# The second layer norm moves into the experts' block, and SyncE waits for the scatters

## The chip, the core and the metric

The kernel runs on one core of a Trainium2 chip. Its engines are TensorE (PE, with its weight loads as PEld), VectorE (DVE), ScalarE (ACT), GpSimd (POOL) and SyncE (SP), each with its own instruction stream; they wait for one another by semaphores. SP, ACT and POOL issue DMA transfers ("SPq" and so on are what an engine's sequencer does itself). The metric is the time of one execution in device microseconds (us); smaller is better.

## What is computed

One layer of an encoder with post-norm, on 1024 + 512 tokens of 1024 features, all in float32:

```python
h = LN1(ALPHA*x + Mixer(x));  x = LN2(ALPHA*h + HierMoE(h))

def _layer_norm(x, g, b):
    mu = jnp.mean(xf, axis=-1, keepdims=True)
    var = jnp.mean(jnp.square(xf - mu), axis=-1, keepdims=True)
    return (xf - mu) * lax.rsqrt(var + LN_EPS) * g + b
```

The mixer is a neighbourhood attention beside a short convolution. HierMoE routes each token to 2 of 32 experts (top-1 of 4 groups, then top-2 of 8), each `silu(x @ w_gate) * (x @ w_up) @ w_down` with 512 hidden features, and adds the two weighted results. The change touches the last step, LN2, alone.

## The kernel before

The program is a row of blocks: projections (line 119), mixer (454), routing (1257; POOL issues four small DMAs in it), experts (1489) and `combine` (1763; POOL issues none). The profile names a block by the line of its `with`. A block gives each engine its own stream. At its end every engine executes a DRAIN, POOL collects a semaphore from the others and lets them all go (two EVENT_SEMAPHORE of POOL, one of each of the others); only then does any engine start on the next block.

**The experts' block** works through blocks of 128 (token, expert) pairs. Their number is known only at run time (`used`), so `rounds` (line 1522) runs a loop over the largest possible number, 56, and skips the body of those that are not used; in this run 36 are used and 20 are empty rounds, a few branches on each engine. For each used block POOL gathers the rows of `h_rows` (line 1568), PE multiplies, and POOL scatters the result (line 1585; 39 gathers and 36 scatters in this run), adding it onto `acc_rows` in HBM, which already holds ALPHA\*h, scaled. A scatter adds 16 to `y_out[0]` or `y_out[1]` when it has landed, in turn by block. SP streams the weights into `e_raw`; ACT and DVE split each 128x2048 piece into `e_hi` and `e_lo` (lines 1604 and 1655), 64 KB each in every partition. When SP is through with the weights it loads LN2's gain and offset (lines 1550, 1551) and is at the end of its stream. POOL, after its rounds, waits for all scatters and gathers (lines 1594 to 1597).

**`combine`** is LN2, on 12 row tiles of 128 tokens. The order is that of the streams: SP issues 12 loads of `c_acc` (line 1786), each with a semaphore of its own. Per tile, ACT sums the row (`total`, line 1809), DVE makes the negative mean (1830), ACT the sum of squares (`squared`, 1815), POOL the variance (`c_var`, 1798) and its power of -0.5 (`c_rstd`, 1801, with the constant `c_neg_half` from line 1794), and DVE two passes (gain, 1835, and offset, 1842). ACT runs one tile's sum ahead, DVE does the offset of a tile behind the gain of the next. SP stores each finished tile (line 1789) and waits for all stores.

Of the kernel before, what the change touches and what calls it, by code (L numbers as in the profile page):

```python
# [16 lines left out]
F32 = mybir.dt.float32  # L17
F32R = mybir.dt.float32r
# [6 lines left out]
P = 128  # L25
# [1451 lines left out]
                          start=(g == 0), stop=(g == NP - 1)).then_inc(hots_used, 1)  # L1477


def experts(nc, a, h_rows, acc_rows, ident, r, raw, raw_in, ahead):  # L1480

# [5 lines left out]
    with ExitStack() as ctx:  # L1489
        sb = lambda n, s, d=F32: ctx.enter_context(nc.sbuf_tensor(n, s, d))  # L1490
        sem = lambda n: ctx.enter_context(nc.semaphore(n))
        hi, lo = sb("e_hi", [P, GU + DN, 2048], F32R), sb("e_lo", [P, GU + DN, 2048], F32R)
        xg = sb("e_xg", [P, 2, D])
        index = sb("e_index", [P, 2], I32)
        out_index = sb("e_out_index", [P, 2], I32)
# [17 lines left out]
        ht_ok = sem("e_ht_ok")  # L1513
        h_hi_ok, h_lo_ok = sem("e_h_hi_ok"), sem("e_h_lo_ok")
        y_ok = [sem("e_y0_ok"), sem("e_y1_ok")]
        block = ctx.enter_context(nc.Block())

        def plan(eng, name, b, top=NEXP - 1):
# [16 lines left out]
        def _(sp):  # L1535
# [14 lines left out]
            sp.dma_start(ahead["ln_g"][:, :], a["ln"][2:3, :].broadcast_to([P, D])).then_inc(ahead["ln_in"], 16)  # L1550
            sp.dma_start(ahead["ln_b"][:, :], a["ln"][3:4, :].broadcast_to([P, D])).then_inc(ahead["ln_in"], 16)

        @block.gpsimd
        def _(pool):
            for s in (gate_ok, hid_ok, ht_ok, *x_lo_ok, xt_ok, h_lo_ok, *y_ok):
                pool.sem_inc(s, 1)

            def gather(b, i, s):

                copied, turned, last = pool.to_reg(b + 1), pool.to_reg(b), pool.to_reg(i * 16 + 16)  # L1560
                pool.wait_ge(x_lo_ok[0], 1)
                if not isinstance(b, int) or b >= 2:
                    pool.wait_ge(xt_ok, turned)
                    pool.wait_ge(xg_in[s], last)
                pool.tensor_copy(index[:, s:s + 1], r["table"][:, bass.ds(b, 1)]).then_inc(index_ok, 1)
                pool.wait_ge(x_lo_ok[0], 1)
                pool.wait_ge(index_ok, copied)
                pool.indirect_dma_start(out=xg[:, s, :], out_offset=None, in_=h_rows,
                                        in_offset=bass.IndirectOffsetOnAxis(ap=index[:, s:s + 1], axis=0))\
                    .then_inc(xg_in[s], 16)  # L1570

            def body(b, i, s, more):
                gather(b + 3, i + 1 + s, 1 - s)
                halves, copied = pool.to_reg(b + 2), pool.to_reg(b + 1)
                before, last = pool.to_reg(i * 16 + 16), pool.to_reg((i + s) * 16 + 16)
                pool.wait_ge(index_ok, 1)
                pool.wait_ge(y_out[s], before)
                pool.tensor_copy(out_index[:, s:s + 1], r["dest"][:, bass.ds(b, 1)]).then_inc(dest_ok, 1)
                pool.wait_ge(index_ok, 1)
                pool.wait_ge(dest_ok, copied)  # L1580
                pool.wait_ge(y_ok[0], halves)
                pool.wait_ge(y_ok[1], halves)
                pool.wait_ge(y_out[1 - s], last)

                pool.indirect_dma_start(out=acc_rows, in_=y[:, s, :], in_offset=None, compute_op=ALU.add,  # L1585
                                        out_offset=bass.IndirectOffsetOnAxis(ap=out_index[:, s:s + 1], axis=0))\
                    .then_inc(y_out[s], 16)

            gather(0, 0, 0)
            gather(1, 0, 1)  # L1590
            gather(2, 1, 0)
            rounds(pool, body)
            n = pool.value_load(r["used"][0:1, 0:1], min_val=1, max_val=NBLK - 1)
            pool.wait_ge(y_out[0], (n + 1) // 2 * 16 + 16)
            pool.wait_ge(y_out[1], n // 2 * 16 + 16)
            pool.wait_ge(xg_in[0], (n + 4) // 2 * 16 + 16)
            pool.wait_ge(xg_in[1], (n + 3) // 2 * 16 + 16)

        @block.scalar
        def _(act):  # L1600
# [42 lines left out]
            silu(0)  # L1643
            gate_up(1)
            rounds(act, body)

        @block.vector
        def _(dve):
# [52 lines left out]
            gate_up(0)  # L1701
            gate_up(1)
            rounds(dve, body)

        @block.tensor
        def _(pe):
# [50 lines left out]
            rounds(pe, body)  # L1757


def combine(nc, acc_rows, ahead, out):  # L1760


    with ExitStack() as ctx:  # L1763
        sb = lambda n, s, d=F32: ctx.enter_context(nc.sbuf_tensor(n, s, d))
        sem = lambda n: ctx.enter_context(nc.semaphore(n))
        ln_g, ln_b, ln_in = ahead["ln_g"], ahead["ln_b"], ahead["ln_in"]
        acc, res = sb("c_acc", [P, NSUB, D]), sb("c_res", [P, NSUB, D])
        junk = sb("c_junk", [P, 4, D])
        sums, nmean, squares, var, rstd = (sb(f"c_{n}", [P, NSUB]) for n in ("sums", "nmean", "squares", "var", "rstd"))
        neg_half = sb("c_neg_half", [P, 1])  # L1770
        const_ok = sem("c_const_ok")
        rows_in = [sem(f"c_rows_in{t}") for t in range(NSUB)]
        sum_ok = sem("c_sum_ok")
        mean_ok = sem("c_mean_ok")
        square_ok = sem("c_square_ok")
        eps_ok = sem("c_eps_ok")
        rstd_ok = sem("c_rstd_ok")
        gain_ok = sem("c_gain_ok")
        done = sem("c_done")
        stored = sem("c_stored")  # L1780
        block = ctx.enter_context(nc.Block())

        @block.sync
        def _(sp):
            for t in range(NSUB):
                sp.dma_start(acc[:, t, :], acc_rows[t * P:(t + 1) * P, :]).then_inc(rows_in[t], 16)  # L1786
            for t in range(NSUB):
                sp.wait_ge(done, t + 1)
                sp.dma_start(out[t * P:(t + 1) * P, :], res[:, t, :]).then_inc(stored, 16)
            sp.wait_ge(stored, NSUB * 16)  # L1790

        @block.gpsimd
        def _(pool):
            pool.memset(neg_half[:, :], -0.5).then_inc(const_ok, 1)
            pool.wait_ge(const_ok, 1)
            for t in range(NSUB):
                pool.wait_ge(square_ok, t + 1)
                pool.tensor_scalar(var[:, t:t + 1], squares[:, t:t + 1], 1.0 / D, EPS / ALPHA ** 2, ALU.mult, ALU.add)\  # L1798
                    .then_inc(eps_ok, 1)
                pool.wait_ge(eps_ok, t + 1)  # L1800
                pool.tensor_tensor(rstd[:, t:t + 1], var[:, t:t + 1], neg_half[:, :], ALU.pow).then_inc(rstd_ok, 1)  # L1801

        @block.scalar
        def _(act):
            def total(t):
                act.wait_ge(rows_in[t], 16)
                if t > 1:
                    act.wait_ge(sum_ok, t - 1)  # L1808
                act.activation(junk[:, t % 2, :], acc[:, t, :], ACT.Copy, accum_out=sums[:, t:t + 1]).then_inc(sum_ok, 1)  # L1809

            def squared(t):
                act.wait_ge(mean_ok, t + 1)
                if t > 1:
                    act.wait_ge(square_ok, t - 1)
                act.activation(junk[:, 2 + t % 2, :], acc[:, t, :], ACT.Square, bias=nmean[:, t:t + 1],  # L1815
                               accum_out=squares[:, t:t + 1]).then_inc(square_ok, 1)

            total(0)
            for t in range(NSUB):
                if t < NSUB - 1:  # L1820
                    total(t + 1)
                squared(t)

        @block.vector
        def _(dve):
            dve.wait_ge(ln_in, 32)

            def mean(t):
                dve.wait_ge(sum_ok, t + 1)
                dve.tensor_scalar(nmean[:, t:t + 1], sums[:, t:t + 1], -1.0 / D, None, ALU.mult).then_inc(mean_ok, 1)  # L1830

            def gain(t):

                dve.wait_ge(mean_ok, t + 1)
                dve.scalar_tensor_tensor(res[:, t, :], acc[:, t, :], nmean[:, t:t + 1], ln_g[:, :],
                                         ALU.add, ALU.mult).then_inc(gain_ok, 1)

            def offset(t):

                dve.wait_ge(gain_ok, t + 1)  # L1840
                dve.wait_ge(rstd_ok, t + 1)  # L1841
                dve.scalar_tensor_tensor(res[:, t, :], res[:, t, :], rstd[:, t:t + 1], ln_b[:, :],  # L1842
                                         ALU.mult, ALU.add).then_inc(done, 1)

            mean(0)
            for t in range(NSUB):
                if t < NSUB - 1:
                    mean(t + 1)
                gain(t)
                if t:  # L1850
                    offset(t - 1)
            offset(NSUB - 1)


def encoder(nc, a, out):

    qk = nc.dram_tensor("qk", [2 * HP, P, NCOL], F32, kind="Internal").ap()
# [3 lines left out]
    with ExitStack() as ctx:  # L1861
# [20 lines left out]
        with ExitStack() as late:  # L1882
# [8 lines left out]
                "ln_in": late.enter_context(nc.semaphore("c_ln_in")),  # L1891
            }
            route(nc, a, logits, ident, r, raw, raw_in, ahead)
            experts(nc, a, h_rows, acc_rows, ident, r, raw, raw_in, ahead)
            combine(nc, acc_rows, ahead, out)


def layouts(inp):
# [52 lines left out]
```

## Time and profile before

| | us |
|---|---|
| time, median of 3 runs | 2224.86 (2221.87 to 2225.1) |
| time of the profiled execution | 2223.48 |
| its span | 2221.6 |
| last scatter issued | 2166.98 |
| first load of `c_acc` issued | 2181.36 |
| last offset of LN2 ends | 2218.53 |

Starts are counted from the beginning of the span. A row of a timeline is start, duration, engine, line, operation, out<-in, count and, in brackets, the idle time before it with what ended it. "DMA to landing" is the time from the issue of a transfer until its semaphore has all of its counts. POOL's durations contain what it waits for inside an instruction.

### The profile page before, as it was taken

The numbers are of one execution on the slowest core, as the hardware profiler recorded it, in microseconds if no ns is written. First come the engines' busy times: TensorE is split into PE (matmuls) and PEld (weight loads), VectorE is DVE, ScalarE is ACT, GpSimd is POOL, SyncE is SP. The second block draws the span as 40 slices with busy tenths as digits, with TensorE's granted clock in tenths as the row PEclk, the third lists the DMA queues.
The fourth block names the chain that finished last, engine by engine and source line by source line (L and its number), as shares of the span: only waits on it lengthen the run. The fifth ranks groups of instructions, "written<-read, shape, count | busy, mean of one in ns | idle before, by whom it ended". The sixth has DMA issues, their size and how long they took to land. (4 is left out here: it accounts for less than half of the span.)

```text
span 2221.6 us, 34590 instructions
## 1 busy us (share of the span) xinstructions
PE 2060.8 (93%) x10014; PEld 1660.6 (75%) x10015; DVE 1309.1 (59%) x1854; ACT 951.2 (43%) x1161; POOL 438.5 (20%) x539
## 2 busy tenths in 40 slices
PE   7999699999999999999999999759999999999980
PEld 6988477788877778887777888647887888888860
DVE  4440266633466663346666334478986759999845
ACT  3111133344323334432333343017775647777644
POOL 0000433300023330001231000111222322223324
PEclk9999799999999999999999999859999999999995
DMA  7331544522433442244333223258999879999966
GB/s 252 143 119 48 162 135 138 169 90 99 155 145 132 143 159 94 97 147 152 116 125 115 99 94 123 86 211 327 393 348 353 318 265 393 392 393 393 355 204 236
DMA packets 103193, 439.80 MB, mean 198 GB/s; under 512 B 20096, under 2 KB 21632, under 8 KB 77520
## 3 DMA queue, kind: packets, MB, share of 16 engines
q1 hardware_dynamic: 65536, 335.64, 39.5%
q0 software_dynamic: 33536, 89.12, 13.8%
q10 hardware_dynamic: 4064, 14.32, 1.7%
q8 instruction: 30, 0.49, 0.1%
q14 instruction: 27, 0.22, 0.0%
HBM read 391.54 MB, written 47.81 MB: 198 GB/s over the span
## 5 line engine op out<-in xcount | busy, mean ns | idle before, releaser
L1655 DVE TENSOR_TENSOR e_lo<-e_raw,e_hi 128x2048 fp32r<-128x2048 f32 x192 | 431.8, 2287 | 88.0 <-ACT e_hi L1604 81.3
L859 DVE TENSOR_TENSOR w_lo<-w_raw,w_hi 128x1024 fp32r<-128x1024 f32 (+1 forms) x167 | 195.4, 1170 | 363.7 <-ACT w_hi L705 363.4
L1604 ACT ACTIVATE e_hi<-e_raw 128x2048 fp32r<-128x2048 f32 x192 | 360.0, 1915 | 108.7 <-issue 75.8
L1081 PE MATMUL bank<-x_hi,w_hi 128*128 128x512 f32 x960 | 390.8, 407 | 11.2 <-DVE w_lo L859 11.2
L1083 PE MATMUL bank<-x_hi,w_lo 128*128 128x512 f32 x960 | 375.9, 392 | 0.0
L1082 PE MATMUL bank<-x_lo,w_hi 128*128 128x512 f32 x960 | 375.5, 391 | 0.0
L1081 PEld LDWEIGHTS bank<-x_hi,w_hi 128*128 128x128 f32 x960 | 180.8, 188 | 79.4 <-issue 44.9
L1722 PE MATMUL e_ps<-e_hi,e_x_hi 128*128 128x512 f32 x576 | 232.4, 403 | 4.6 <-DVE e_x_lo L1662 4.6
L1723 PE MATMUL e_ps<-e_lo,e_x_hi 128*128 128x512 f32 x576 | 228.7, 397 | 0.0
L1724 PE MATMUL e_ps<-e_hi,e_x_lo 128*128 128x512 f32 x576 | 228.5, 397 | 0.0
L1083 PEld LDWEIGHTS bank<-x_hi,w_lo 128*128 128x128 f32 x960 | 180.7, 188 | 39.2
L705 ACT ACTIVATE w_hi<-w_raw 128x1024 fp32r<-128x1024 f32 (+1 forms) x167 | 166.1, 994 | 95.1 <-PE bank L1083 85.6
L1082 PEld LDWEIGHTS bank<-x_lo,w_hi 128*128 128x128 f32 x960 | 181.2, 189 | 31.7
L1585 POOL DMA_INDIRECT acc_rows<-e_y,e_out_index x36 | 94.9, 2637 | 453.2 <-DVE e_y L1698 453.2
L648 POOL DMA_DIRECT2D val<-v_rows x128 | 87.7, 691 | 314.8 <-PE bank L1146 313.5
L691 POOL TENSOR_SCALAR mom<-mom 128x1 f32<-128x1 f32 x12 | 14.8, 1236 | 638.3 <-DVE mom L1028 638.3
L1722 PEld LDWEIGHTS e_ps<-e_hi,e_x_hi 128*128 128x128 f32 x576 | 109.0, 189 | 31.4 <-issue 6.2
L1724 PEld LDWEIGHTS e_ps<-e_hi,e_x_lo 128*128 128x128 f32 x576 | 108.9, 189 | 26.6
L1723 PEld LDWEIGHTS e_ps<-e_lo,e_x_hi 128*128 128x128 f32 x576 | 109.0, 189 | 24.9
L1722 PE MATMUL e_ps<-e_hi,e_h_hi 128*128 128x512 f32 x288 | 118.0, 410 | 6.9 <-DVE e_h_lo L1693 6.9
L1724 PE MATMUL e_ps<-e_hi,e_h_lo 128*128 128x512 f32 x288 | 114.7, 398 | 0.0
L1723 PE MATMUL e_ps<-e_lo,e_h_hi 128*128 128x512 f32 x288 | 114.7, 398 | 0.0
(271 smaller groups left out, 3512.4 us busy)
## 6 DMA issues: line engine op xcount, KB each, us to landing
e_raw<-in_w_e_gate SPq DMA_DIRECT2D x64, 1024.0 KB, 9.3
e_raw<-in_w_e_up SPq DMA_DIRECT2D x64, 1024.0 KB, 9.9
e_raw<-in_w_e_down SPq DMA_DIRECT2D x64, 1024.0 KB, 11.5
w_raw<-in_w_cxb SPq DMA_DIRECT2D x72, 512.0 KB, 4.0
w_raw<-in_w_gates SPq DMA_DIRECT2D x72, 512.0 KB, 3.2
qkv_edge_w<-in_w_edge SPq DMA_DIRECT2D x8, 1024.0 KB, 6.6
val<-v_rows POOLq DMA_DIRECT2D x112, 64.0 KB, 2.6
bias<-in_score_bias POOLq DMA_DIRECT2D x16, 416.0 KB, 4.2
```

Of the source, the lines that this page charges most:

```text
L648: pool.dma_start(val[0:n * KCOLS, cb, j, :], src[:, key_start(cb):key_start(cb) + KCOLS, :])\
L705: act.activation(w_hi[:, half % 2, 0:width], w_raw[:, half % 2, 0:width], ACT.Copy)\
L859: dve.tensor_tensor(w_lo[:, half % 2, 0:width], w_raw[:, half % 2, 0:width], w_hi[:, half % 2, 0:width].bitcast(F32), ALU.subtract).then_i ...
L1081: pe.matmul(ps, w_hi[:, half % 2, w], hi, start=start, stop=False)
L1082: pe.matmul(ps, w_hi[:, half % 2, w], lo, start=False, stop=False)
L1083: return pe.matmul(ps, w_lo[:, half % 2, w], hi, start=False, stop=stop)
L1585: pool.indirect_dma_start(out=acc_rows, in_=y[:, s, :], in_offset=None, compute_op=ALU.add, out_offset=bass.IndirectOffsetOnAxis(ap=out_in ...
L1604: act.activation(hi[:, slot, :], raw[:, slot, :], ACT.Copy).then_inc(hi_ok[part], 1)
L1655: dve.tensor_tensor(lo[:, slot, :], raw[:, slot, :], hi[:, slot, :].bitcast(F32), ALU.subtract)\
L1722: pe.matmul(out[:, :], left_hi[:, t], hi[:, slot, w], start=(first and j == 0), stop=False)
L1723: pe.matmul(out[:, :], left_hi[:, t], lo[:, slot, w], start=False, stop=False)
L1724: last = pe.matmul(out[:, :], left_lo[:, t], hi[:, slot, w], start=False, stop=(last_k and j == 3))
```

## The change

`combine` and its block are gone; its streams stand at the end of the experts' block, engine by engine, behind `rounds`.

- SP, after LN2's gain and offset, reads `used`, waits on `y_out[0]` and `y_out[1]` itself, by the same counts as POOL, and issues the 12 loads. POOL still waits for scatters and gathers.
- The splits `e_hi` and `e_lo` are allocated last, in a scope that closes at once, so that `c_acc` and `c_res` stand in their memory. The scratch rows `junk` are a view of two slots of `e_raw`.
- The first four tiles have a semaphore each as before; from the fifth on two tiles share one, and both wait for 32.
- POOL's constant is made by a memset of -0.25 at the block's start and an addition behind its last waits.
- The instructions of the layer norm and their order on each engine stay.

```diff
-        hi, lo = sb("e_hi", [P, GU + DN, 2048], F32R), sb("e_lo", [P, GU + DN, 2048], F32R)
...
+        with ExitStack() as weights:
+            hi, lo = (weights.enter_context(nc.sbuf_tensor(n, [P, GU + DN, 2048], F32R)) for n in ("e_hi", "e_lo"))
+
+
+        acc, res = sb("c_acc", [P, NSUB, D]), sb("c_res", [P, NSUB, D])
+        junk = raw[:, 0:2, :].rearrange("p c n -> p (c n)").rearrange("p (t n) -> p t n", t=4)
...
+        rows_in = [sem(f"c_rows_in{t}") for t in range(8)]
+        rows_in = [(rows_in[t], 16) if t < 4 else (rows_in[2 + t // 2], 32) for t in range(NSUB)]
...
             sp.dma_start(ahead["ln_b"][:, :], a["ln"][3:4, :].broadcast_to([P, D])).then_inc(ahead["ln_in"], 16)
 
+            n = sp.value_load(r["used"][0:1, 0:1], min_val=1, max_val=NBLK - 1)
+            sp.wait_ge(y_out[0], (n + 1) // 2 * 16 + 16)
+            sp.wait_ge(y_out[1], n // 2 * 16 + 16)
+            for t in range(NSUB):
+                sp.dma_start(acc[:, t, :], acc_rows[t * P:(t + 1) * P, :]).then_inc(rows_in[t][0], 16)
+            for t in range(NSUB):
+                sp.wait_ge(done, t + 1)
+                sp.dma_start(out[t * P:(t + 1) * P, :], res[:, t, :]).then_inc(stored, 16)
+            sp.wait_ge(stored, NSUB * 16)
+
         @block.gpsimd
         def _(pool):
             for s in (gate_ok, hid_ok, ht_ok, *x_lo_ok, xt_ok, h_lo_ok, *y_ok):
                 pool.sem_inc(s, 1)
+            pool.memset(quarter[:, :], -0.25).then_inc(const_ok, 1)
...
             pool.wait_ge(xg_in[1], (n + 3) // 2 * 16 + 16)
+            pool.tensor_tensor(neg_half[:, :], quarter[:, :], quarter[:, :], ALU.add).then_inc(const_ok, 1)
+            pool.wait_ge(const_ok, 2)
+            for t in range(NSUB):
+                pool.wait_ge(square_ok, t + 1)
...
             rounds(act, body)
 
+            def total(t):
+                act.wait_ge(*rows_in[t])
...
             rounds(dve, body)
+            ln_g, ln_b = ahead["ln_g"], ahead["ln_b"]
+            dve.wait_ge(ahead["ln_in"], 32)
...
-def combine(nc, acc_rows, ahead, out):
...
-            experts(nc, a, h_rows, acc_rows, ident, r, raw, raw_in, ahead)
-            combine(nc, acc_rows, ahead, out)
+            experts(nc, a, h_rows, acc_rows, ident, r, raw, raw_in, ahead, out)
```

## Rows read from the trace of the kernel before

**Rows 1.** Tail by stages: stretch, length; busy PE, PEld, DVE, ACT, POOL; clock; DMA share, GB/s.

```profile
2172.98:2181.36 8.38, 0.00 (x0) 0.00 (x0) 0.00 (x0) 0.00 (x0) 0.00 (x0) 0.50 0.00 0
2181.36:2184.93 3.57, 0.00 (x0) 0.00 (x0) 0.00 (x0) 0.00 (x0) 0.10 (x1) 0.50 0.69 250
2184.93:2218.53 33.60, 0.00 (x0) 0.00 (x0) 29.78 (x36) 26.71 (x48) 24.86 (x24) 0.50 0.82 328
```

**Rows 2.** Block's end L1489: ns min/median/max, first and last start; last, SP's waits.

```profile
L1489 SPq DRAIN  x1: 125/125/125, 2133.3 to 2133.3; - x1
L1489 ACTq DRAIN  x1: 14/14/14, 2170.7 to 2170.7; - x1
L1489 PEldq DRAIN  x1: 13/13/13, 2170.8 to 2170.8; - x1
...
L1489 POOLq DRAIN  x1: 6185/6185/6185, 2174.9 to 2174.9; - x1
L1489 DVEq DRAIN  x1: 17/17/17, 2175.1 to 2175.1; - x1
...
SPq L1489 <- PEq L1489: 47.9, 1, 47.9
```

**Rows 3.** The last scatter: its landing (line 1585, 2165 to 2175), POOL's timeline.

```profile
DMA to landing us min/median/max: 6.0/6.0/6.0
...
2166.98 1.59 POOL L1585 DMA_INDIRECT acc_rows<-e_y,e_out_index  x1 [9.91 <-DVE e_y L1698]
```

**Rows 4.** Timeline, start of the layer norm.

```profile
2188.68 0.18 POOL L1798 TENSOR_SCALAR c_var<-c_squares 128x1 f32<-128x1 f32 x1 [7.20 <-ACT c_junk L1815]
...
2191.00 1.28 DVE L1842 SCALAR_TENSOR_TENSOR c_res<-c_res,c_rstd,ln_b 128x1024 f32<-128x1024 f32 x1
...
2192.30 0.34 SPq L1789 DMA_DIRECT2D out<-c_res  x1
...
2192.91 1.04 ACT L1809 ACTIVATE c_junk<-c_acc 128x1024 f32<-128x1024 f32 x1
```

**Rows 5.** Timeline, end of the layer norm.

```profile
2212.39 0.81 POOL L1798 TENSOR_SCALAR c_var<-c_squares 128x1 f32<-128x1 f32 x1
...
2214.84 0.76 POOL L1798 TENSOR_SCALAR c_var<-c_squares 128x1 f32<-128x1 f32 x1
...
2215.68 1.47 POOL L1801 TENSOR_TENSOR c_rstd<-c_var,c_neg_half 128x1 f32<-128x1 f32 x1
```

**Rows 6.** The twelve loads, line 1786: issues and time to landing.

```profile
L1786 SPq DMA_DIRECT2D c_acc<-acc_rows x12: 331/458/1001, 2181.4 to 2187.3; - x12
...
DMA to landing us min/median/max: 3.5/9.1/13.0
```

**Rows 7.** Waits from 1476 to 1500, the experts' start: total us, times, longest.

```profile
PE e_ps L1714 <- DMA e_xg<-h_rows,e_index: 9.3, 1, 9.3
```

**Rows 8.** The instructions on `e_lo`: DVE's splits.

```profile
L1655 DVE TENSOR_TENSOR e_lo<-e_raw,e_hi x192: 2276/2284/2376, 1483.3 to 2153.7; 128x2048 fp32r<-128x2048 f32 x192
```

**Rows 9.** The end of `combine`'s block, L1763.

```profile
L1763 POOLq DRAIN  x1: 1592/1592/1592, 2215.6 to 2215.6; - x1
...
L1763 SPq DRAIN  x1: 7/7/7, 2221.3 to 2221.3; - x1
```

**Rows 10.** POOL's DRAIN of two earlier blocks; POOL's timeline before the mixer's.

```profile
L454 POOLq DRAIN  x1: 4374/4374/4374, 1426.7 to 1426.7; - x1
...
L1257 POOLq DRAIN  x1: 371/371/371, 1447.8 to 1447.8; - x1
...
1396.50 1.23 POOL L691 TENSOR_SCALAR mom<-mom 128x1 f32<-128x1 f32 x1 [218.11 <-DVE mom L1028]
...
1426.75 0.57 POOL L693 TENSOR_TENSOR mom<-mom,neg_half 128x1 f32<-128x1 f32 x1
```

**Rows 11.** POOL's timeline in the experts' loop, behind the scatter of 2151.32.

```profile
2152.34 1.50 POOL L1565 COPY e_index<-table 128x1 int32 x1
...
2156.87 0.20 POOL L1578 COPY e_out_index<-dest 128x1 int32 x1
```

More of the change, by code:

```diff
@@ L1477, in _, with experts @@
                           start=(g == 0), stop=(g == NP - 1)).then_inc(hots_used, 1)
-def experts(nc, a, h_rows, acc_rows, ident, r, raw, raw_in, ahead):
+def experts(nc, a, h_rows, acc_rows, ident, r, raw, raw_in, ahead, out):
     with ExitStack() as ctx:
@@ L1515, in experts @@
         y_ok = [sem("e_y0_ok"), sem("e_y1_ok")]
+        with ExitStack() as weights:
+            hi, lo = (weights.enter_context(nc.sbuf_tensor(n, [P, GU + DN, 2048], F32R)) for n in ("e_hi", "e_lo"))
+        acc, res = sb("c_acc", [P, NSUB, D]), sb("c_res", [P, NSUB, D])
+        junk = raw[:, 0:2, :].rearrange("p c n -> p (c n)").rearrange("p (t n) -> p t n", t=4)
+        sums, nmean, squares, var, rstd = (sb(f"c_{n}", [P, NSUB]) for n in ("sums", "nmean", "squares", "var", "rstd"))
+        quarter, neg_half = sb("c_quarter", [P, 1]), sb("c_neg_half", [P, 1])
+        const_ok = sem("c_const_ok")
+        rows_in = [sem(f"c_rows_in{t}") for t in range(8)]
+        rows_in = [(rows_in[t], 16) if t < 4 else (rows_in[2 + t // 2], 32) for t in range(NSUB)]
+        sum_ok = sem("c_sum_ok")
+        mean_ok = sem("c_mean_ok")
+        square_ok = sem("c_square_ok")
+        eps_ok = sem("c_eps_ok")
+        rstd_ok = sem("c_rstd_ok")
+        gain_ok = sem("c_gain_ok")
+        done = sem("c_done")
+        stored = sem("c_stored")
         block = ctx.enter_context(nc.Block())
@@ L1597, in _ @@
             pool.wait_ge(xg_in[1], (n + 3) // 2 * 16 + 16)
+            pool.tensor_tensor(neg_half[:, :], quarter[:, :], quarter[:, :], ALU.add).then_inc(const_ok, 1)
+            pool.wait_ge(const_ok, 2)
+            for t in range(NSUB):
+                pool.wait_ge(square_ok, t + 1)
+                pool.tensor_scalar(var[:, t:t + 1], squares[:, t:t + 1], 1.0 / D, EPS / ALPHA ** 2, ALU.mult, ALU.add)\
+                    .then_inc(eps_ok, 1)
+                pool.wait_ge(eps_ok, t + 1)
+                pool.tensor_tensor(rstd[:, t:t + 1], var[:, t:t + 1], neg_half[:, :], ALU.pow).then_inc(rstd_ok, 1)
         @block.scalar
@@ L1645, in _, with squared @@
             rounds(act, body)
+            def total(t):
+                act.wait_ge(*rows_in[t])
+                if t > 1:
+                    act.wait_ge(sum_ok, t - 1)
+                act.activation(junk[:, t % 2, :], acc[:, t, :], ACT.Copy, accum_out=sums[:, t:t + 1]).then_inc(sum_ok, 1)
+            def squared(t):
+                act.wait_ge(mean_ok, t + 1)
+                if t > 1:
+                    act.wait_ge(square_ok, t - 1)
+                act.activation(junk[:, 2 + t % 2, :], acc[:, t, :], ACT.Square, bias=nmean[:, t:t + 1],
+                               accum_out=squares[:, t:t + 1]).then_inc(square_ok, 1)
+            total(0)
+            for t in range(NSUB):
+                if t < NSUB - 1:
+                    total(t + 1)
+                squared(t)
         @block.vector
@@ L1703, in _, with mean, gain, offset @@
             rounds(dve, body)
+            ln_g, ln_b = ahead["ln_g"], ahead["ln_b"]
+            dve.wait_ge(ahead["ln_in"], 32)
+            def mean(t):
+                dve.wait_ge(sum_ok, t + 1)
+                dve.tensor_scalar(nmean[:, t:t + 1], sums[:, t:t + 1], -1.0 / D, None, ALU.mult).then_inc(mean_ok, 1)
+            def gain(t):
+                dve.wait_ge(mean_ok, t + 1)
+                dve.scalar_tensor_tensor(res[:, t, :], acc[:, t, :], nmean[:, t:t + 1], ln_g[:, :],
+                                         ALU.add, ALU.mult).then_inc(gain_ok, 1)
+            def offset(t):
+                dve.wait_ge(gain_ok, t + 1)
+                dve.wait_ge(rstd_ok, t + 1)
+                dve.scalar_tensor_tensor(res[:, t, :], res[:, t, :], rstd[:, t:t + 1], ln_b[:, :],
+                                         ALU.mult, ALU.add).then_inc(done, 1)
+            mean(0)
+            for t in range(NSUB):
+                if t < NSUB - 1:
+                    mean(t + 1)
+                gain(t)
+                if t:
+                    offset(t - 1)
+            offset(NSUB - 1)
         @block.tensor
@@ L1757, in _ @@
             rounds(pe, body)
-def combine(nc, acc_rows, ahead, out):
[L1763 to L1852, printed above, removed]
```

## The prediction

> **What bounds the kernel now.** The whole-span shares (PE busy 93%) say nothing about this change: it touches only what lies behind the last product. I therefore read the tail by stages first [rows 1]: behind the landing of the last scatter 8.38 us in which no engine computes and no DMA moves a byte, 3.57 us until the first row tile is there, 33.60 us of layer norm, and then the last store and the end. The reader should see the first row: five zeros and 0 GB/s.
>
> What fills these 8.38 us is in the rows of the block's end [rows 2, 3]. The last scatter is issued at 2166.98 and has landed 6.0 us later, at 2172.98. SP had nothing left since 2133.3; ACT and PE reached the end of the block at 2170.7 and 2170.8, DVE at 2175.1. POOL gets through its empty rounds and its four waits at 2174.9, and then its DRAIN takes 6185 ns, to 2181.12. Only then the two semaphore events follow, SP is let go, and the first load of `c_acc` is issued at 2181.36. The view of SP's waits puts these 47.9 us down to PE; the rows show that PE had been done for ten microseconds and that POOL's DRAIN was last. So of the hole, about 1.9 us are POOL's way through the empty rounds after the landing, 6.2 us are its DRAIN, and 0.2 us the barrier.
>
> In the layer norm the engines run in a fixed beat: POOL's pair of var (0.81) and rstd (1.47 us) begins every 2.45 us, 2212.39 and 2214.84 [rows 5], hardly with a gap, and DVE's 36 instructions, three a tile, fill 29.78 us, 2.48 us a tile [rows 1]. At the start, with DVE hardly at work, the same var takes POOL 0.18 us [rows 4]; so I take DVE to set the beat.
>
> **The change part by part.**
>
> *SP waits for the scatters itself.* SP is free from 2133.3 on [rows 2]; nothing stands behind its new wait but the loads and the stores. Its register load of the number of blocks lies in these 40 us. It is released by the landing at 2172.98. From a release to SP's issue the trace has 0.02 us (the first tile ends at 2191.00 + 1.28, its store is issued at 2192.30 [rows 4]); I take 0.05. The first load is issued at 2173.03 instead of 2181.36: **-8.33 us**.
>
> *Are the others there in time?* The first tile lands 3.57 us after its issue [rows 1], at 2176.60. ACT is there at 2170.7 and DVE, which needs ACT's first sum, at 2175.1 [rows 2]; POOL is through its waits at 2174.9 and is needed first at 2188.68 - 8.33 = 2180.35 [rows 4]. All of them wait for the load as now, with 1.5 us of cover for the last of them, DVE; nothing is lost. If DVE came later than its first sum, each further microsecond would count in full.
>
> *Two tiles on one semaphore from the fifth on.* The twelve tiles land 3.5 us after the first issue (2181.4) to 13.0 us after the last (2187.3), so from 2184.9 to 2200.3: 1.40 us a tile [rows 6]. The sum of tile 4 starts at 2192.91 [rows 4]; tile 5, for which it must now wait too, is there at 2184.9 + 5 x 1.40 = 2191.9. Cover 1.0 us; the later pairs have more, since the beat of 2.45 us is slower than 1.40. Without cover it would cost one tile, 1.4 us, once. I take 0.
>
> *POOL's constant.* A memset of 0.10 us (the 0.10 in the second row of [rows 1] is the like one of `c_neg_half`) now stands on POOL between the start of the experts' block and the first gather, for which PE then waits 9.3 us [rows 7]. It costs 0 to 0.2 us; I take **+0.1**. The addition that makes -0.5 runs at 2175 under the load's 3.57 us: 0.
>
> *Memory.* The weights' splits stand elsewhere and the rows of the layer norm lie in their place. The 192 splits into `e_lo` write six slots at different addresses and take 2276 ns at least and 2284 in the middle [rows 8]. No address stands out: 0. The bounds are -1.5 to +1.5 us, if each of the 192 changed by 8 ns (the gap between that least and that middle) in either direction.
>
> *Where POOL's DRAIN goes.* It isn't removed: one block has one DRAIN, and it now stands behind POOL's last rstd, at the end of the kernel. What does it cost there? In the old last block it took 1592 ns from 2215.6, of which rstd, which ends at 2217.15, is all but 0.08 us [rows 5, 9]: with no DMA issued by POOL in the block it costs nothing beyond the last instruction. At the end of the route block, four DMAs, 371 ns; of the mixer 4374 from 1426.7, while the last pow ends at 1427.32, so 3.77 us are left behind it [rows 10]. There POOL had not worked for 218 us before 1396.50 and issued no DMA in that time: every transfer had long landed, four pairs of small instructions had been executed since, and the DRAIN still wanted its 3.77 us. In the experts' block too it began when POOL had waited out all its DMAs. Hence I read it as a price of the DRAIN itself, which neither waiting nor computing pays off, and take all 6.19 us (the same DMAs, 36 scatters and 39 gathers, stand before it), from the end of the last rstd. That is 2217.15 - 8.33 + 0.1 = 2208.92, so the DRAIN ends at 2215.11. The old path, last tile and store and SP, reaches its own DRAIN at 2221.3 - 8.33 + 0.1 = 2213.1 [rows 9]. POOL is later by **2.0 us**. Behind a DRAIN come 0.24 us of events (2181.12 to 2181.36). The span ends at 2215.35. The bounds: 0 (the DRAIN pays while POOL stands idle before it, or beside the last rstd) and 3.0 us (1 us more than in the experts' block).
>
> The Trainium skill, VectorE: DVE Perf Modes, section The DRAIN you can't avoid, says of the frame's DRAINs that they are constant at about 12 ns on all five engines. By that rule the last block's end would cost nothing more, and the change would give the whole 8.2 us. ACT's, PE's and DVE's 14, 13 and 17 ns agree with it; POOL's 6185 does not.
>
> **Sum**, against the profiled execution (span 2221.6, time 2223.48, so 1.9 us outside the span): -8.33 + 0.1 + 2.0 = -6.2 us, span 2215.4, time 2217.3. The median of the three runs shown, 2224.86, lies 1.4 above the profiled execution; from it the sum gives 2218.7. I forecast the middle, **2218.0 us**.
>
> **The rivals.**
>
> *The DRAIN is free at the end.* For it: 13 to 17 ns on the other engines, and transfers that have landed 35 us before. Against it: the mixer's 3.77 us. Then only SP's path counts: -8.2 us, 2215.2 from the profiled time, 2216.6 from the median. Chance 0.27.
>
> *The change doesn't do what it says:* the loads start early, but a second thing holds the layer norm: the experts' stage ends later by the memset and the addresses, or the tiles come late. For it: the bounds of +1.5 (addresses), +0.2 and +1.4 (pair), and a DRAIN of 3.0; together 6.1, which leaves 6.1 - 8.33 = -2.2 us, 2221.9 between the same two starting points. Against it: each has its cover. Chance 0.12.
>
> *Slower: POOL's instructions pay what the DRAIN paid.* If POOL must first clear behind its DMAs before it works on, it does so in the layer norm, where its pair is on the chain. A copy of 128x1 behind a scatter took 1.50 us, one a moment later 0.20 [rows 11]: 1.3 us. Once, under the load, that is hidden. It decides if it comes with each of the twelve pairs: 12 x 1.3 = 15.6, so -8.2 + 15.6 = +7.4 us, 2231. It turns from gain to loss at 0.7 us a pair. Against it: in the mixer, where the DRAIN was still unpaid, the same kind of pair took 1.23 + 0.57 us [rows 10], less than the beat here. Chance 0.04.
>
> **How the numbers follow.** Forecast 0.57, free DRAIN 0.27, little gained 0.12, slower 0.04. The range takes in the free DRAIN and the +-1.5 us of the addresses below, and the little gain above: 2214.0 to 2222.0; outside it lie the slow case and some of the spread of the runs (2221.87 to 2225.1), together under 0.2. What a measurement can tell from no change is 0.2%, 4.4 us. The forecast of -6.2 is above it by 1.8, so 0.92 of it counts as faster, nearly all of the free DRAIN, and 0.1 of the little gain: 0.52 + 0.26 + 0.01 = 0.79. Slower: 0.04 with some rest of the third case, 0.05. Same: 0.16.
>
> **What the profile afterwards would show.** Right: the first load of `c_acc` within 0.1 us of the scatter's landing, and the stretch without any work gone; ACT's first sum 3.6 us behind; a layer norm of 33.6 us; one POOL DRAIN of about 6 us behind the last rstd, ending some 2 us after SP's. Wrong: POOL's DRAIN short (then 8.2 us), or the last DRAIN longer than the 6.2 seen, or var and rstd with gaps before them, or a later last scatter, which would say that the experts' stage moved.

## The result, and the profile after

| | before | after |
|---|---|---|
| time, median (us) | 2223.95 (four runs, 2221.87 to 2225.1) | 2211.11 (four runs, 2209.71 to 2211.35) |
| ratio, 95% interval | | 0.9943 [0.993, 0.9955] |
| profiled execution: time, span | 2223.48, 2221.6 | 2211.17, 2209.6 |
| first gather of the experts' block issued | 1481.69 | 1481.35 |
| last scatter issued | 2166.98 | 2161.31 |
| from there to the end of the span | 54.6 | 48.3 |

The kernel is 12.8 us faster by the medians; 2218.0 was forecast, and 2211.11 lies below the range. The last two lines of the table split the 12.0 us of the span: 6.3 us come from behind the last scatter, which is what the sum said (-8.33 + 2.0). The other 5.7 us were won before it: the last scatter comes earlier. Of them 0.3 were there at the first gather, and 5.3 came in the experts' stage between the two (685.3 us before, 680.0 after). That is one profile of each; in a second set of runs the changed kernel was 11.1 us faster by the medians, with a stage of 681.3 us.

First the tail by stages, with the columns of [rows 1]; the first stretch is the last scatter's flight, the last one the end:

```profile
core 0: us, PE busy (x) PEld busy (x) DVE busy (x) ACT busy (x) POOL busy (x), PEclk, DMA share, GB/s
2161.31:2167.29 5.98, 0.00 (x0) 0.00 (x0) 0.00 (x0) 0.00 (x0) 1.59 (x1) 0.59 0.54 88
2167.29:2167.34 0.05, 0.00 (x0) 0.00 (x0) 0.00 (x0) 0.00 (x0) 0.00 (x0) 0.50 0.00 0
2167.34:2170.85 3.51, 0.00 (x0) 0.00 (x0) 0.00 (x0) 0.00 (x0) 0.19 (x1) 0.50 0.70 253
2170.85:2204.53 33.68, 0.00 (x0) 0.00 (x0) 29.79 (x36) 26.71 (x48) 24.85 (x24) 0.50 0.83 328
2204.53:2209.60 5.07, 0.00 (x0) 0.00 (x0) 0.00 (x0) 0.00 (x0) 0.00 (x0) 0.50 0.32 130
```

The stretch of 8.38 us without any work is 0.05 us long now. The layer norm itself is what it was: 33.68 us for 33.60, DVE's 36 instructions 29.79 for 29.78. The end of the block, with the columns of [rows 2]:

```profile
L1489 PEldq DRAIN  x1: 13/13/13, 2166.2 to 2166.2; - x1
...
L1489 POOLq DRAIN  x1: 7727/7727/7727, 2201.6 to 2201.6; - x1
...
L1489 SPq DRAIN  x1: 7/7/7, 2207.4 to 2207.4; - x1
```

and the last instructions ahead of it, from the timeline:

```profile
2201.67 1.47 POOL L1635 TENSOR_TENSOR c_rstd<-c_var,c_neg_half 128x1 f32<-128x1 f32 x1
2203.24 1.28 DVE L1778 SCALAR_TENSOR_TENSOR c_res<-c_res,c_rstd,ln_b 128x1024 f32<-128x1024 f32 x1 [0.51 <-POOL c_rstd L1635]
```

POOL's DRAIN of 7.7 us begins beside the last rstd, which ends at 2203.14, and ends at 2209.35: 6.2 us behind it, as long as it lasted in the old place, though the last scatter had landed 36 us earlier. SP is at its own DRAIN at 2207.4. POOL ends 2.0 us after SP.

Then the experts' stage. Twelve successive 128x512 products from the middle of it, before and after; the step between two starts is what counts, since the durations overlap:

```profile
1604.84 0.39 PE L1722 MATMUL e_ps<-e_hi,e_x_hi 128*128 128x512 f32 x1
...
1607.40 0.39 PE L1724 MATMUL e_ps<-e_hi,e_x_lo 128*128 128x512 f32 x1
```

and of the kernel after:

```profile
1604.70 0.39 PE L1807 MATMUL e_ps<-e_hi,e_x_hi 128*128 128x512 f32 x1
...
1607.20 0.39 PE L1809 MATMUL e_ps<-e_hi,e_x_lo 128*128 128x512 f32 x1
```

Eleven steps take 2.56 us before, 233 ns each, and 2.50 us after, 227 ns each. The granted clock is 1.00 from 1534 to 2100 in both profiles, so it isn't the clock. Nothing in the diff touches these instructions; only the addresses of their operands differ. The groups by line of the page say the same over the whole run. The kernel before, a product of the mixer and one of the experts with the same operand sizes (last columns: busy us, mean ns of one | idle time ahead):

```profile
L1083 PE MATMUL bank<-x_hi,w_lo 128*128 128x512 f32 x960 | 375.9, 392 | 0.0
...
L1723 PE MATMUL e_ps<-e_lo,e_x_hi 128*128 128x512 f32 x576 | 228.7, 397 | 0.0
```

and the experts' one after:

```profile
L1808 PE MATMUL e_ps<-e_lo,e_x_hi 128*128 128x512 f32 x576 | 225.7, 392 | 0.0
```

So the page of before held the sign: the experts' products took 397 ns where the mixer's took 392.

### The profile page after: what moved, and what is told of

The parts are those of the page before. It is cut to its first block and busy times, and to the rows that moved or that the text cites. A ratio compares the mean times of both kernels' runs of the same rounds, so it can differ in the third digit from the quotient of the medians.

```text
span 2209.6 us, 34584 instructions
## 1 busy us (share of the span) xinstructions
PE 2051.8 (93%) x10014; PEld 1660.7 (75%) x10015; DVE 1310.7 (59%) x1854; ACT 951.2 (43%) x1161; POOL 453.6 (21%) x540
## 5 line engine op out<-in xcount | busy, mean ns | idle before, releaser
L1081 PE MATMUL bank<-x_hi,w_hi 128*128 128x512 f32 x960 | 390.8, 407 | 11.3 <-DVE w_lo L859 11.3
L1807 PEld LDWEIGHTS e_ps<-e_hi,e_x_hi 128*128 128x128 f32 x576 | 109.0, 189 | 37.2 <-issue 15.6
L753 ACT ACTIVATE prob<-sbias,small 128x384 f32<-128x384 f32 (+2 forms) x96 | 57.4, 598 | 132.6 <-DVE small L917 109.7
```

The costliest lines, as they stand in the source:

```text
L1081: pe.matmul(ps, w_hi[:, half % 2, w], hi, start=start, stop=False)
L1807: pe.matmul(out[:, :], left_hi[:, t], hi[:, slot, w], start=(first and j == 0), stop=False)
```

## The experiments

Each ratio is against the kernel before in runs on the same chip. "Step" is the median step of successive products. "Distance" is the offset of the left operand's tile minus that of the split's slot, modulo 2048 bytes, worked out from the tiles' sizes in the order of allocation. The order before is `e_hi`, `e_lo` (six slots of 8 KB, so 49152 bytes each; the 64 KB in the description of the kernel ahead is wrong), `e_xg` (8192), two index tiles of 8 bytes a partition that take 32 each, then `e_x_hi` and `e_x_lo` (4096 each). From `e_hi` to `e_x_hi` that is 2 x 49152 + 8192 + 64 = 52 x 2048 + **64**. After, the splits stand behind all of them: no index tile lies between, and the distance is **0**. Since a slot, a tile of a left operand and the way from `e_hi` to `e_lo` are whole multiples of 2048, all pairs of the stage share it. Within a slot the products take four successive parts of 512 bytes of the left operand with four successive parts of 2048 bytes of the split. So their own distances are the one in the table plus 0, 512, 1024 or 1536, and at a distance of 0 all four have the median step of 227 ns: multiples of 512 make no difference.

| kernel | distance | step, ns | first gather to last scatter, us | behind it, us | median, us | ratio [95%] |
|---|---|---|---|---|---|---|
| before | +64 | 233 | 685.3 | 54.6 | 2223.95 | |
| after | 0 | 227 | 680.0 | 48.3 | 2211.11 | 0.9943 [0.993, 0.9955] |
| after, again | 0 | 227 | 681.3 | 48.3 | 2212.59 | 0.9951 [0.9938, 0.9965] |
| splits last | 0 | 227 | 681.7 | 54.5 | 2219.64 | 0.9979 [0.997, 0.9988] |
| tail alone | +64 | 233 | 685.8 | 48.2 | 2217.51 | 0.9971 [0.9959, 0.9984] |
| before, pads | +128 | 232 | 685.7 | 54.4 | 2223.06 | 0.9996 [0.9987, 1.0005] |
| after, pad 64 | -64 | 229 | 681.8 | 48.1 | 2214.32 | 0.9956 [0.9943, 0.997] |
| after, pad 96 | -96 | 232 | 688.7 | 48.2 | 2217.27 | 0.9968 [0.9956, 0.9979] |
| left operands first | 0 | 227 | 681.4 | 54.5 | 2218.44 | 0.9974 [0.9964, 0.9983] |
| left operands last | 0 | 227 | 682.3 | 54.6 | 2219.39 | 0.9981 [0.9972, 0.999] |
| index tiles last | 0 | 227 | 682.4 | 54.5 | 2219.63 | 0.9979 [0.997, 0.9988] |

**The two halves apart.** The kernel before with nothing changed but the place of the splits:

```diff
-        hi, lo = sb("e_hi", [P, GU + DN, 2048], F32R), sb("e_lo", [P, GU + DN, 2048], F32R)
...
         y = sb("e_y", [P, 2, D])
+        hi, lo = sb("e_hi", [P, GU + DN, 2048], F32R), sb("e_lo", [P, GU + DN, 2048], F32R)
```

> The kernel before with one edit: e_hi and e_lo are allocated behind the other tiles of the experts' block, as in the changed kernel; combine keeps its own block. The tail from the last scatter's issue (54.6 us before, 48.3 after) must stay near 54.6 by every theory. Place theory (the products read the splits faster where they now lie): experts' stage from the first gather's issue to the last scatter's 680 us as in the changed kernel, not 685.3; products of one chunk start 227 ns apart, not 233; time about 5.3 us below before. Joined-block theory (the stage gains because it is one block with other semaphores and streams) and chance theory (the two profiled executions differ by themselves): 685 us, 233 ns, no change.

And the changed kernel with splits and row tiles at the old addresses:

```diff
+        with ExitStack() as weights:
+            hi, lo = (weights.enter_context(nc.sbuf_tensor(n, [P, GU + DN, 2048], F32R)) for n in ("e_hi", "e_lo"))
+        acc, res = sb("c_acc", [P, NSUB, D]), sb("c_res", [P, NSUB, D])
         xg = sb("e_xg", [P, 2, D])
...
-        with ExitStack() as weights:
-            hi, lo = (weights.enter_context(nc.sbuf_tensor(n, [P, GU + DN, 2048], F32R)) for n in ("e_hi", "e_lo"))
...
-        acc, res = sb("c_acc", [P, NSUB, D]), sb("c_res", [P, NSUB, D])
```

> The changed kernel, but e_hi and e_lo stand at the addresses that they had before, and c_acc and c_res over them; everything else as in the changed kernel. Prediction's own sum: 6.2 us below before, nearly all in the tail. Place theory: 6.3 us below before (tail 48.3 us), experts' stage 685 us and 233 ns between products, so about 6 us slower than the changed kernel. Joined-block theory: 12 us below before, like the changed kernel. Chance theory: anything between, 6 to 12 us.

The first was 4.6 us faster than before, with the old tail (54.5 us); the second 6.7 us, with the old stage (685.8) and the new tail (48.2). The parts add up: 4.6 + 6.7 = 11.3 beside 12.8 and 11.1 for the whole, within the intervals. One group by line, taken from 1600 to 2010, shows which of the two has the slow products. Of the first:

```profile
L1723 PE MATMUL e_ps<-e_lo,e_x_hi 128*128 128x512 f32 x367 | 142.9, 389 | 0.0
```

Of the second:

```profile
L1808 PE MATMUL e_ps<-e_lo,e_x_hi 128*128 128x512 f32 x361 | 142.5, 395 | 0.0
```

So the address part is shown, and by itself: it needs no instruction of the change.

**Which address?** Pads ahead of and behind the splits in the kernel before, and one of 64 bytes ahead of the splits in the changed kernel:

```diff
+        front = sb("e_front", [P, 16])
         hi, lo = sb("e_hi", [P, GU + DN, 2048], F32R), sb("e_lo", [P, GU + DN, 2048], F32R)
+        behind = sb("e_behind", [P, 16])
```

> The kernel before with two unused tiles of 64 bytes in every partition, one ahead of e_hi and one behind e_lo: the splits move by 64 bytes (their rows begin 32 instead of 96 bytes behind a multiple of 128, as in the changed kernel), what follows by 128. Offset theory (it is the offset within 128 bytes that counts): 227 ns between products, stage 680 us, 5.3 us below before. Region theory (it is where in the memory, next to which other tiles, the splits lie): 233 ns, 685 us, no change.

```diff
+        front = sb("e_front", [P, 16])
         with ExitStack() as weights:
```

> The changed kernel with one unused tile of 64 bytes ahead of e_hi, so that the rows of the splits begin 96 bytes behind a multiple of 128, as in the kernel before, while their region stays the new one. Offset theory: 233 ns between products, stage 685 us, about 6 us slower than the changed kernel, 6.3 us below before. Region theory: 227 ns, like the changed kernel, 12 us below before.

The pads changed the absolute offset of the splits and took the distance from 64 to 128: no gain. The pad in the changed kernel gave a step of 229 ns, between the two. The first run contradicts the theory that the offset of the splits within 128 bytes counts (227 ns expected, 232 seen), and the second fits neither theory. The distance is consistent with all four kernels so far. That is tested directly by three orders that reach 0 with other absolute offsets and other neighbours. The left operands ahead of the splits:

```diff
+        front = sb("e_front", [P, 16])
+        x_hi, x_lo = sb("e_x_hi", [P, D], F32R), sb("e_x_lo", [P, D], F32R)
+        h_hi, h_lo = sb("e_h_hi", [P, DE], F32R), sb("e_h_lo", [P, DE], F32R)
         hi, lo = sb("e_hi", [P, GU + DN, 2048], F32R), sb("e_lo", [P, GU + DN, 2048], F32R)
```

> The kernel before with another order of the tiles: the left operands e_x_hi, e_x_lo, e_h_hi, e_h_lo stand ahead of the splits e_hi and e_lo (which move up by 12 KB), gathered rows, gate, hidden and y behind them as before. The first row of each lies 32 bytes behind a multiple of 128, as in the changed kernel. Left theory (the products gain because their left operands stand ahead of the splits, low in the memory): 227 ns between products, experts' stage 680 to 682 us, 4 to 5 us below before. Split theory (it is where the splits themselves stand, at 111 KB instead of 78): 233 ns or something between, less than 2 us below before.

the splits and then the left operands behind all the others:

```diff
         y = sb("e_y", [P, 2, D])
+        hi, lo = sb("e_hi", [P, GU + DN, 2048], F32R), sb("e_lo", [P, GU + DN, 2048], F32R)
+        x_hi, x_lo = sb("e_x_hi", [P, D], F32R), sb("e_x_lo", [P, D], F32R)
+        h_hi, h_lo = sb("e_h_hi", [P, DE], F32R), sb("e_h_lo", [P, DE], F32R)
```

> The kernel before with the opposite order: gathered rows, gate, hidden and y ahead of the splits (which stand at 98.7 KB, 32 bytes behind a multiple of 128), the left operands last, at 197 KB. Left theory: 232 to 233 ns between products, stage 685 us, no change from before. Split theory: near 227 ns, stage 680 to 682 us, 4 to 5 us below before.

and the kernel before with only the two index tiles moved, 64 bytes in all:

```diff
-        index = sb("e_index", [P, 2], I32)
-        out_index = sb("e_out_index", [P, 2], I32)
...
         y = sb("e_y", [P, 2, D])
+        index = sb("e_index", [P, 2], I32)
+        out_index = sb("e_out_index", [P, 2], I32)
```

> The kernel before with one edit: the two 8-byte tiles e_index and e_out_index, which stood between the gathered rows and the left operands, are allocated last. The splits stay where they were (352 bytes behind a multiple of 2048); the left operands move down by 64 bytes, so that they too begin 352 behind a multiple of 2048 (416 before). Distance theory (products start every 227 ns where left operand and split lie at equal offsets, later where they don't: so far 227 at a distance of 0, 233 at +64, 229 at -64, 232 at +128): 227 ns, experts' stage 680 to 682 us, 4 to 5 us below before. Own-offset theory (the splits must begin 32 bytes behind a multiple of 128) and region theory (they must stand further up): 233 ns, 685 us, no change.

All three have the step of 227 ns and are 4.0 to 5.3 us faster. In the last one the splits stand exactly where they stood before (233 ns), so their own offset isn't it. Nor is that of the left operands: in the changed kernel they stand equally far behind a multiple of 2048 as in the kernel before, where the step was 233. A pad of 96 bytes in the changed kernel went the other way:

```diff
+        front = sb("e_front", [P, 24])
         with ExitStack() as weights:
```

> The changed kernel with 96 unused bytes ahead of e_hi: the splits begin at a multiple of 128 (512 behind one of 2048), the left operands stay at 416, so their distance is 96 bytes. Distance theory: 229 to 233 ns between products, 2 to 5 us slower than the changed kernel. Own-offset theory: 227 ns or less. Region theory: 227 ns.

The step is 232 ns and the stage 688.7 us. Beside it on the same chip the changed kernel ran once more as it is:

> The changed kernel itself, beside the next one on the same chip. 12.4 us below before, as measured; tail from the last scatter's issue 48.3 us.

It stands at 2212.59, the padded one at 2217.27: 4.7 us for 96 bytes. The same group by line, of the kernel with the index tiles last:

```profile
L1723 PE MATMUL e_ps<-e_lo,e_x_hi 128*128 128x512 f32 x367 | 142.9, 389 | 0.0
```

and of the one with the pad of 96:

```profile
L1809 PE MATMUL e_ps<-e_lo,e_x_hi 128*128 128x512 f32 x359 | 141.7, 395 | 0.0
```

The kernel before has a like pair in the mixer, which none of the changes touches. Both groups below (by line, from 300 to 1425) have the same right operand `y_hi`. Worked out from the order of allocation in the same way, the left operand `w_lo` lies at a distance of 0 from it, and `m_lo` at 160 modulo 512:

```profile
L1083 PE MATMUL bank<-y_hi,w_lo 128*128 128x512 f32 x192 | 74.7, 389 | 0.0
...
L1210 PE MATMUL bank<-y_hi,m_lo 128*128 128x512 f32 x96 | 38.0, 395 | 0.0
```

**Why 5 us and not 15?** 36 blocks of 72 such products, 6 ns each, are 15.6 us. A first theory had the rest lost to the stream of the weights. The second half of each of the experts' own weight loads was therefore left out, in the kernel before and in the one with the index tiles last:

```diff
-def load_expert(sp, a, r, raw, raw_in, b, part, free):
+def load_expert(sp, a, r, raw, raw_in, b, part, free, n=2048):
...
-        sp.dma_start(raw[:, slot, :], a[("w_e_gate", "w_e_up", "w_e_down")[slot // 2]][bass.ds(e * 2 + c % 2, 1), :, :]
+        sp.dma_start(raw[:, slot, 0:n], a[("w_e_gate", "w_e_up", "w_e_down")[slot // 2]][bass.ds(e * 2 + c % 2, 1), :, 0:n]
...
-                                lambda c: sp.wait_ge(lo_ok[part], v * (GU, DN)[part] + c + 1))
+                                lambda c: sp.wait_ge(lo_ok[part], v * (GU, DN)[part] + c + 1), 1024)
```

> The kernel before, but every load of expert weights behind the first expert's brings only the first 1024 of a row's 2048 elements; the second half of each slot keeps the first expert's weights, so the output is another one. All engines do the same instructions. Products 233 ns apart. It is the base for the next run: stream theory (what the products gain is mostly eaten by the weights' stream) makes nothing of this run alone; if the stream bounds the experts' stage at all, the stage is shorter than 685 us here.

> The same half loads, with the two index tiles allocated last (left operands and splits at equal offsets, products 227 ns apart). Gained by the products: 36 blocks x 72 products x 6 ns = 15.6 us, of which the whole loads let 4 to 5 us through. Stream theory: with half the bytes nearly all of it comes through, the stage 12 to 16 us shorter than in the run beside it. Engine theory (ACT, DVE or PE's own waits between chunks eat it, not the stream): again 3 to 5 us.

The rate from 1720 to 2000 fell from 351 to 207 GB/s, but half the bytes alone changed nothing in the time: 2223.7 against 2223.8, ratio 0.9999 [0.999, 1.0009]. So the stream doesn't bound the stage. With the index tiles last the stage was 678.9 us instead of 685.8, the median was 2217.1, 6.6 us below the other, its ratio 0.9973 [0.9961, 0.9986]. Not 12 to 16 us; the theory falls. Whether the 2.6 us beyond the 4.0 of whole loads are real, the intervals don't say.

What is left is the order among the engines. The waits from 1720 to 2000, of PE's weight loads and of PE (for what: total us, times, longest), in the kernel before:

```profile
PEld e_ps L1722 <- issue: 0.6, 2, 0.4
...
PE e_ps L1722 <- DVE e_x_lo L1662: 0.2, 1, 0.2
```

and after:

```profile
PEld e_ps L1807 <- issue: 4.5, 14, 0.6
...
PE e_ps L1807 <- DVE e_x_lo L1719: 0.6, 2, 0.4
```

Three such idle times before, sixteen after: at the first product of a block PE now stands idle nearly each time (280 us hold 15 to 16 blocks). One such place in the timeline after:

```profile
1890.07 1.28 DVE L1719 TENSOR_TENSOR e_x_lo<-e_ps,e_x_hi 128x512 fp32r<-128x512 f32 x2
...
1890.95 0.60 PE L1825 MATMUL e_ps<-ident,e_hid 128*128 128x128 f32 x4
...
1891.60 0.19 PEld L1807 LDWEIGHTS e_ps<-e_hi,e_x_hi 128*128 128x128 f32 x1 [0.28 <-issue]
```

DVE finishes the next block's `e_x_lo` at 1891.35, and PE, which had started its last transposes at 1890.95, loads the first weights at 1891.60, 0.25 us behind the end of `e_x_lo`. In PE's stream a wait for `e_x_lo` stands ahead of a block's first product. The load follows the end of `e_x_lo` by 0.21 to 0.27 us in 29 of the 33 blocks from 1534 to 2140. It does so in 28 of 33 in the kernel before too, but there PE's transposes ended at about the same time. Worked out over the blocks of this stretch, the 24 down products take 0.14 us less and the 48 others 0.28, and the pause ahead of a block's first product grows from 0.10 us to 0.33 to 0.37. That leaves 0.42 - 0.25 = 0.17 us a block, 6 us in 36, which is about the 5.3 seen. That the pause eats the rest is read from the traces. That it ends with DVE's `e_x_lo` follows from the constant lag, but no run moved `e_x_lo` to try it, and what in turn sets the time of `e_x_lo` stays open.

**POOL's DRAIN.** The changed kernel without it at the experts' end:

```diff
-        block = ctx.enter_context(nc.Block())
+        block = ctx.enter_context(nc.Block(no_gpsimd_drain=True))
```

> The changed kernel, but the experts' block, now the last, is closed without POOL's DRAIN (POOL's DMAs have all been waited for by their semaphores long before). DRAIN theory (6.2 us behind POOL's last rstd, of which 2.0 lie behind SP's end): no 7.7 us DRAIN of POOL at the end, the span ends some 0.3 us after SP's end of the block, 2.0 us below the changed kernel, about 14.5 us below before. Rival (something else of POOL's, or the stores' landing, ends the kernel): no difference from the changed kernel.

and the same kernel again, beside the second run of the changed one:

> The changed kernel without POOL's DRAIN at the end of the last block, once more beside the changed kernel itself. DRAIN theory: tail 46.3 us from the last scatter's issue, 2.0 us below the run beside it. Rival (what the DRAIN did is done behind the span instead): the span 2.0 us shorter, the time the same.

The block's end, of the first (columns as before):

```profile
L1489 SPq EVENT_SEMAPHORE  x2: 17/17/17, 2208.2 to 2208.4; - x2
L1489 POOLq EVENT_SEMAPHORE  x2: 17/17/17, 2208.3 to 2208.4; - x2
...
L1489 SPq DRAIN  x1: 7/7/7, 2208.2 to 2208.2; - x1
```

POOL has no DRAIN; its events follow SP's DRAIN within 0.2 us. From the last scatter to the end it is 46.3 and 45.9 us instead of 48.3: the 2.0 us of the prediction's step, and 0.4 more in one of the two. Of the time less can be told: the medians are 2211.08 and 2211.9 beside 2211.11 and 2212.59 with the DRAIN, ratios 0.9946 [0.9932, 0.9959] and 0.994 [0.9927, 0.9954]. The stage was 681.6 and 684.0 us long in these two profiles, and 680.0 and 681.3 in the two with the DRAIN: it varies by more than the DRAIN is worth. What lies outside the span is 1.8 us in both profiled executions and 1.6 with the DRAIN, so most of the 2.0 us isn't just moved behind the span. So the DRAIN's place and length in the trace are shown; a gain in time isn't.

## Why the prediction missed

It forecast 2218.0, and the kernel with the tail alone took 2217.51. What missed was one term.

- **The step that failed** is "Memory", with "No address stands out: 0. The bounds are -1.5 to +1.5 us". It looked at DVE's 192 splits [rows 8] alone, and these did stay: 2275 ns at least and 2285 in the middle, for 2276 and 2284. But the moved tiles have readers as well. Every product of the experts reads a split and a left operand, 72 a block, and each became 6 ns shorter. The term was -4.0 to -5.3 us by the four kernels with the address part alone, and -6.4 by the whole change against the tail alone; its bounds should have gone over all the instructions that touch a moved tile. As bounds, the page offered 397 against 392 ns: 5 ns x 72 x 36 = 13 us at most.
- "SP waits for the scatters itself", -8.33: right. Landing 2167.29, first load 2167.34, the 0.05 us that were taken.
- "Are the others there in time": right. ACT's first sum starts at 2170.85, 3.51 us behind the first load's issue, and waited for the load.
- "Two tiles on one semaphore", 0: right by the length of the layer norm, 33.68 us.
- "POOL's constant", +0.1: not to be seen. The first gather was issued 0.34 us earlier than before, and among all the profiles its start varies by 3 us; the addition (0.19 us) lies under the load.
- "Where POOL's DRAIN goes", +2.0: right, and it was the step with two answers. The DRAIN was neither paid off by 36 us since the last landing nor beside POOL's work in the layer norm. The Trainium skill (VectorE: DVE Perf Modes, section The DRAIN you can't avoid) states about 12 ns, on all five engines, for the DRAINs of a kernel's preamble and postamble. PE's 13 and SP's 7 ns are of that size; POOL's 7727 is not, so that figure doesn't carry over to POOL's DRAIN at the end of a block.
- The rival of the free DRAIN (-8.2 us) would have come nearest to the time, 2215.2 to 2216.6, but for a wrong reason: the DRAIN stands in the trace. The slower rival fell: var and rstd took 0.75 to 0.82 and 1.47 us as before.
- "A later last scatter, which would say that the experts' stage moved" stood under what would show the prediction wrong; it did move, to the other side.

Added up: -6.3 in the tail as forecast, -5.3 in the experts' stage where 0 stood, -0.3 ahead of it.

## What to carry to other kernels

When tiles move, list every instruction that reads or writes them, not only those of the changed code, and compare their durations with the same form elsewhere in the trace: a difference of 1% in the busiest group is worth microseconds. In a chain of blocks, multiply such a difference by the blocks only as an upper bound, since the next wait takes its share (here 10 of 15.6 us). When POOL's stream ends a block, look up its DRAIN there, and ask what stands at the end once the block is gone.

## What the runs showed of the hardware

- The step of successive 128x512 products depends on where their two operands lie in a partition relative to one another: 227 ns at a distance of 0 (nine profiles: the changed kernel twice with and twice without POOL's DRAIN, splits last, the three other orders, and half loads with the index tiles last), 229 at -64 bytes, 232 to 233 at +64, +128 and -96. Distances that differ by 512 bytes have the same step, and 128 is not enough; 256 wasn't tried. Why is open, and whether it is the weight load or the product that is held up the traces don't tell.
- POOL's DRAIN at the end of the experts' block took 6.2 us in both kernels, in the changed one behind POOL's 24 instructions of the layer norm and 36 us after the last of its transfers had landed.
